# A hybrid decoder trunk: layer 0's last convolution chunk all on TensorE, the layer norm's mean a head later, the experts ranked by comparison, head work shared

**Trace summary.** The page is one execution under the profiler, slowest core; times in us unless marked ns, Lnnn a source line. Parts: engine busy times, 40 slices in busy tenths (PEclk is TensorE's granted clock), DMA queues, the critical chain, the costliest instruction groups (busy, mean ns, idle before and its releaser), DMA issues.

```text
span 1453.5 us, 18001 instructions
## 1 busy us (share of the span) xinstructions
PE 1420.7 (98%) x7384; PEld 1203.4 (83%) x7384; DVE 1143.2 (79%) x955; ACT 938.9 (65%) x840; POOL 71.2 (5%) x96
## 2 busy tenths in 40 slices
PE   7999999999999999999999999999999999999997
PEld 6977999988887788888888888888888888888885
DVE  5895555544756888888898898888888889888996
ACT  4434444334554677877777777787787777777774
POOL 6000000003001100000000000000000000001300
PEclk9999999999999999999999999999999999999999
DMA  8621555458633899999999999999999999999990
GB/s 275 220 64 59 163 185 174 176 180 314 239 136 124 315 412 402 381 405 376 368 387 379 376 377 383 386 362 394 375 375 398 375 382 367 384 387 363 410 349 31
DMA packets 156770, 443.54 MB, mean 305 GB/s; under 512 B 7840, under 2 KB 44920, under 8 KB 156680
## 3 DMA queue, kind: packets, MB, share of 16 engines
q1 hardware_dynamic: 152040, 425.47, 77.5%
q0 software_dynamic: 4496, 16.32, 2.9%
q10 hardware_dynamic: 144, 0.52, 0.1%
HBM read 427.02 MB, written 15.27 MB: 304 GB/s over the span
## 4 chain that ended last, share of the span: by engine, by line
PE 94%; DVE 3%; ACT 1%; issue 1%; DMA 1%; SPq 0%; POOL 0%; POOLq 0%; DVEq 0%; ACTq 0%
PE bank L1937 21%; PE bank L1917 14%; PE bank L1920 14%; PE bank L1913 14%; PE bank L1584 8%; PE bank L1586 8%; PE bank L1585 8%; PE bank L1949 2%; PE bank L1513 1%; PE bank L1695 1%; PE bank L1666 1%; DMA ring<-in_l_w_in_dram 1%; DVE l_w L1063 0%; PE bank L1881 0%; ACT l_w L771 0%
## 5 line engine op out<-in xcount | busy, mean ns | idle before, releaser
L1370 DVE TENSOR_TENSOR w_lo<-ring,w_hi 128x2048 fp32r<-128x2048 f32 x336 | 767.7, 2290 | 105.8 <-ACT w_hi L945 58.0
L945 ACT ACTIVATE w_hi<-ring 128x2048 fp32r<-128x2048 f32 x336 | 634.7, 1914 | 80.2 <-PE bank L1937 41.3
L1913 PE MATMUL bank<-w_hi,x_hi 128*128 128x512 f32 x896 | 244.6, 395 | 0.0
L1917 PE MATMUL bank<-w_hi,x_lo 128*128 128x512 f32 x896 | 240.1, 390 | 0.4 <-DVE x_lo L1428 0.4
L1920 PE MATMUL bank<-w_lo,x_hi 128*128 128x512 f32 x896 | 239.7, 389 | 0.0
L1063 DVE TENSOR_TENSOR l_w<-ring,l_w 128x2048 fp32r<-128x2048 f32 x62 | 142.2, 2294 | 115.3 <-ACT l_w L771 115.1
L1917 PEld LDWEIGHTS bank<-w_hi,x_lo 128*128 128x128 f32 x896 | 168.1, 188 | 36.7 <-DVE x_lo L1428 0.9
L1920 PEld LDWEIGHTS bank<-w_lo,x_hi 128*128 128x128 f32 x896 | 168.2, 188 | 35.3
L1913 PEld LDWEIGHTS bank<-w_hi,x_hi 128*128 128x128 f32 x896 | 164.5, 188 | 31.3
L771 ACT ACTIVATE l_w<-ring 128x2048 fp32r<-128x2048 f32 x62 | 118.5, 1913 | 68.0 <-PE bank L1584 54.7
L1584 PE MATMUL bank<-n_hi,l_w 128*128 128x256 f32 x544 | 152.7, 281 | 2.3 <-DVE n_lo L1055 1.1
(11 more groups left out here) (310 smaller groups left out, 1325.7 us busy)
## 6 DMA issues: line engine op xcount, KB each, us to landing
ring<-in_l_e_gate_dram SPq DMA_DIRECT2D x56, 2048.0 KB, 10.4
ring<-in_l_e_up_dram SPq DMA_DIRECT2D x56, 2048.0 KB, 10.5
ring<-in_l_e_down_dram SPq DMA_DIRECT2D x56, 2048.0 KB, 11.2
ring<-in_l_w_in_dram SPq DMA_DIRECT2D x12, 1024.0 KB, 8.1
ring<-in_l_w_gate_dram SPq DMA_DIRECT2D x11, 1024.0 KB, 5.3
ring<-in_l_w_up_dram SPq DMA_DIRECT2D x11, 1024.0 KB, 7.8
ring<-in_l_w_in_dram SPq DMA_DIRECT2D x5, 2048.0 KB, 9.1
ring<-in_l_w_down_dram SPq DMA_DIRECT2D x5, 2048.0 KB, 8.0
```

The costliest lines, as they stand in the source:

```text
L945: act.activation(split_view(w_hi, u), unit_view(s, u), ACT.Copy).then_inc(hi_ready, 1)
L1370: dve.tensor_tensor(split_view(w_lo, u), unit_view(s, u), split_view(w_hi, u).bitcast(F32), ALU.subtract).then_inc(lo_ready, 1)
L1913: pe.matmul(o, x_hi[:, k, :], w[0][:, kk, :], start=(k == 0), stop=False)
L1917: pe.matmul(o, x_lo[:, k, :], w[0][:, kk, :], start=False, stop=False)
```

**Timings so far.**

| | before |
|---|---|
| time, median of 3 runs | 1453.11 us (1453.04 to 1453.63) |
| the profiled execution, its own time | 1455.25 us |
| its span | 1453.5 us |
| TensorE busy | 1420.7 us (98%) |
| VectorE busy | 1143.2 us (79%) |
| ScalarE busy | 938.9 us (65%) |
| GpSimd busy | 71.2 us (5%) |
| chain that ended last | TensorE 94%, VectorE 3%, ScalarE 1% |

**Reference program.**

```
layer 0: h = rms_norm(x)
         A = forgetting attention, 8 heads x 64, over 256 tokens
         B = GLU -> causal depthwise conv, 512 channels, width 31
             -> LayerNorm over channels -> silu
         x += concat(A, B) @ w_out
         x += swiglu(rms_norm(x), d_ff 2816)
layer 1: x += (mLSTM, 8 heads x 128; rms_norm per head) @ w_out
         x += top-2-of-8 expert swiglu(rms_norm(x), d_ff 3584)
out = rms_norm(x)
```

**Change tried.**

- All 31 taps of the last chunk are made by TensorE, spread over seven heads, and VectorE's share falls from 107 taps to 93. ScalarE adds the bias in head 7 rather than 4. Of 36 `keep_busy` products among the heads one is left. The mean is made one turn later and waits for the bias.
- In layer 1's heads the scaling goes from VectorE to ScalarE and the variance from VectorE to GpSimd; a copy is dropped, as |nq| against the bound is made as max(nq, max(-nq, bound)).
- Ahead of norm 2 (layer 1's first) there are 15 `keep_busy` products rather than 6, and GpSimd's clearing of `hT` waits for the normed rows.
- The two experts are found by counting, for each expert, how many stand ahead of it, rather than by two searches for a maximum.
- In the last norm the second tile is multiplied by the gain before its scale is known, and then scaled half by VectorE and half by ScalarE.

```diff
-    PE_TAPS = 17
+    PE_TAPS = 31
...
+                if t == 1:
+                    sp.wait_ge(sq_done, TT * 5 + 1)
...
             zeros = hT[:, 0:4, :].rearrange("p a b -> p (a b)")
+            pool.wait_ge(xn_ready, 2 * 3)
             pool.memset(zeros, 0.0).then_inc(zeros_ready, 1)
...
             for h in range(H):
+                pool.wait_ge(hsq_ready, TT * h + TT)
+                pool.tensor_scalar(S3(32)[:, :, h], S3(31)[:, :, h], 1.0 / P, EPS, ALU.mult, ALU.add).then_inc(hvar_ready, 1)
                 pool.wait_ge(hvar_ready, h + 1)
...
-                if h == 4:
+                if h == 7:
                     act.wait_ge(conv_pe, 1)
                     act.activation(conv[:, NC4 - 1, :], ps[4][:, 0:T], ACT.Identity,
...
-            for h in range(H + 2):
+            for h in range(H + 3):
...
-                if h >= 2:
+                if h >= 3:
+                    act.wait_ge(hrstd_ready, h - 2)
+                    for t in range(TT):
+                        v = hc[:, t, (h - 3) * P:(h - 2) * P]
+                        act.activation(v, v, ACT.Copy, scale=S3(33)[:, t, h - 3:h - 2]).then_inc(hn_ready, 1)
+                if 2 <= h < H + 2:
...
+            act.wait_ge(moe_done, 5)
+            act.wait_ge(rstd_ready, TT * 4 + 2)
+            act.activation(xn[:, 1, 512:1024], xg_last[:, 512:1024], ACT.Copy, scale=ss[:, 2, 1:2]).then_inc(sq_done, 1)
...
-            LATE = (8, 8, 8, 8, 7, 7)
+            LATE = (5, 5, 5, 5, 5, 4, 3)
...
                 if h == 7:
                     dve.wait_ge(conv_tap, VECTOR_TAPS)
+                    dve.wait_ge(conv_biased, 1)
                     dve.wait_ge(ln_mean, 1)
...
-                    link(dve.tensor_copy(S3(22)[:, :, h], nq))
-                    link(dve.scalar_tensor_tensor(out=S3(23)[:, :, h], in0=S3(22)[:, :, h], scalar=-1.0, in1=S3(22)[:, :, h],
+                    link(dve.scalar_tensor_tensor(out=S3(23)[:, :, h], in0=nq, scalar=-1.0, in1=S3(21)[:, :, h],
                                                   op0=ALU.mult, op1=ALU.max))
-                    link(dve.tensor_tensor(S3(24)[:, :, h], S3(23)[:, :, h], S3(21)[:, :, h], ALU.max))
+                    link(dve.tensor_tensor(S3(24)[:, :, h], nq, S3(23)[:, :, h], ALU.max))
...
-                if 2 <= i < H + 2:
-                    h = i - 2
-                    dve.wait_ge(hsq_ready, TT * h + TT)
-                    dve.tensor_scalar(S3(32)[:, :, h], S3(31)[:, :, h], 1.0 / P, EPS, ALU.mult, ALU.add).then_inc(hvar_ready, 1)
-                if i >= 3:
-                    h = i - 3
-                    dve.wait_ge(hrstd_ready, h + 1)
-                    for t in range(TT):
-                        v = hc[:, t, h * P:(h + 1) * P]
-                        dve.tensor_scalar(v, v, S3(33)[:, t, h:h + 1], None, ALU.mult).then_inc(hn_ready, 1)
...
-            first_max(L, p1, oh1, ss[:, 5, :])
-            link(dve.scalar_tensor_tensor(out=S(l2), in0=S(oh1), scalar=NEG, in1=S(L), op0=ALU.mult, op1=ALU.add))
-            first_max(l2, p2, oh2, ss[:, 6, :])
-            dve.tensor_tensor(S(8), S(oh1), S(oh2), ALU.add).then_inc(mask_ready, 1)
+            link(dve.tensor_tensor(diffs, S3(L).unsqueeze(2).broadcast_to(order4), S3(L).unsqueeze(3).broadcast_to(order4), ALU.subtract))
+            for t in range(TT):
+                link(dve.scalar_tensor_tensor(out=ahead[:, t, :, :], in0=diffs[:, t, :, :], scalar=0.0, in1=earlier[:, :, :],
+                                              op0=ALU.is_equal, op1=ALU.mult))
+            link(dve.scalar_tensor_tensor(out=ahead, in0=diffs, scalar=0.0, in1=ahead, op0=ALU.is_gt, op1=ALU.add))
+            link(dve.tensor_reduce(S(p1).rearrange("p (t e) -> p t e", t=TT), ahead, AX_X, ALU.add))
+            dve.tensor_scalar(S(8), S(p1), 2.0, None, ALU.is_lt).then_inc(mask_ready, 1)
...
-            norm_scale(4)
+            norm_var(4, 0)
+            dve.wait_ge(moe_done, 4)
+            dve.tensor_tensor(xg_last, xres[:, 1, :], gfin[:, :], ALU.mult).then_inc(moe_done, 1)
+            norm_var(4, 1)
+            dve.wait_ge(rstd_ready, TT * 4 + 1)
+            dve.scalar_tensor_tensor(out=xn[:, 0, :], in0=xres[:, 0, :], scalar=ss[:, 2, 0:1], in1=gfin[:, :],
+                                     op0=ALU.mult, op1=ALU.mult).then_inc(fin_ready, 1)
+            dve.wait_ge(rstd_ready, TT * 4 + 2)
+            dve.wait_ge(moe_done, 5)
+            dve.tensor_scalar(xn[:, 1, 0:512], xg_last[:, 0:512], ss[:, 2, 1:2], None, ALU.mult).then_inc(fin_ready, 1)
...
-                        keep_busy(((6, 4), (0, 3))[i == 3][t], (0, 0, 0, 1)[i])
+                        keep_busy(((0, 0), (6, 4), (15, 4), (0, 3))[i][t], (0, 0, 0, 1)[i])
...
-                if i < 4:
-                    conv_by_diagonals(PE_TAPS * i // 4, PE_TAPS * (i + 1) // 4)
-                if i == 7:
+                if i < 7:
+                    conv_by_diagonals(PE_TAPS * i // 7, PE_TAPS * (i + 1) // 7)
+                if i == 8:
                     pe.wait_ge(conv_tap, VECTOR_TAPS)
+                    pe.wait_ge(conv_biased, 1)
...
-                if 1 <= i < 7:
-                    keep_busy(3 if i < 4 else 9, 3)
+                if i == 6:
+                    keep_busy(1, 3)
```

More of the change, by code:

```diff
@@ L162, in bass_hybrid_trunk @@
         slot_no = sb("slot_no", [P, CAP])
-        pick_order = sb("pick_order", [P, TT, NE])
         row_base = sb("row_base", [P, TT, NE])
+        earlier = sb("earlier", [P, NE, NE])
         picks = sb("picks", [P, 8, 2 * TT])
@@ L428, in bass_hybrid_trunk @@
         fin_ready = sem("fin_ready")
+        xg_last = ye[0:P, :]
         stored = sem("stored")
@@ L637, in _ @@
                       allow_small_or_imprecise_dtypes=True).then_inc(pool_chain, 1)
-            pool.iota(pick_order[:, :, :], pattern=[[0, TT], [-1, NE]], base=NE, channel_multiplier=0,
-                      allow_small_or_imprecise_dtypes=True).then_inc(pool_chain, 1)
             pool.memset(ident_b[:, :], 0.0).then_inc(pool_chain, 1)
@@ L642, in _ @@
                       allow_small_or_imprecise_dtypes=True).then_inc(pool_chain, 1)
-            pool.wait_ge(pool_chain, 13)
+            pool.wait_ge(pool_chain, 12)
             pool.affine_select(out=upper[:, :], in_=upper[:, :], compare_op=ALU.is_ge, fill=0.0, base=0,
@@ L654, in _ @@
             pool.memset(GT_split[:, :].bitcast(F32), 0.0).then_inc(pool_chain, 1)
-            pool.wait_ge(pool_chain, 16)
+            pool.wait_ge(pool_chain, 15)
             pool.affine_select(out=neg_sel[:, :, :], in_=neg_sel[:, :, :], compare_op=ALU.not_equal, fill=-1.0,
@@ L659, in _ @@
                                pattern=[[-1, P]], channel_multiplier=1).then_inc(const_ready, 1)
+            pool.memset(earlier[:, :, :], 1.0).then_inc(pool_chain, 1)
+            pool.wait_ge(pool_chain, 16)
+            pool.affine_select(out=earlier[:, :, :], in_=earlier[:, :, :], compare_op=ALU.is_ge, fill=0.0, base=-1,
+                               pattern=[[1, NE], [-1, NE]], channel_multiplier=0).then_inc(pool_chain, 1)
             def rstd_of_norm(i):
@@ L1103, in glu @@
                 if p == 0:
-                    dve.wait_ge(pool_chain, 11)
+                    dve.wait_ge(pool_chain, 10)
                 dve.wait_ge(sg_ready, p + 1)
@@ L1115, in conv_taps @@
                         j, c = n - 3 * TAPS + PE_TAPS, NC4 - 1
-                    if n == 3 * TAPS:
-                        dve.wait_ge(conv_biased, 1)
                     w = dww[:, j * NC4 + c:j * NC4 + c + 1]
@@ L1120, in conv_taps @@
                         dve.wait_ge(u_ready, 1 + c // 2)
-                    if j == 0:
-                        dve.tensor_scalar(conv[:, c, :], upad[:, c, 0:T], w, prm[:, C_DWB + c:C_DWB + c + 1],
+                    if j == 0 or n == 3 * TAPS:
+                        dve.tensor_scalar(conv[:, c, :], upad[:, c, j:j + T], w, prm[:, C_DWB + c:C_DWB + c + 1],
                                           ALU.mult, ALU.add).then_inc(conv_tap, 1)
@@ L1295, in _ @@
             dve.wait_ge(og_ready, 4)
-            for i in range(H + 3):
+            for i in range(H + 1):
                 if i < H:
@@ L1346, in _ @@
                 link(dve.tensor_scalar(S3(L)[:, t, :], ps[0][:, t * NE:(t + 1) * NE], ss[:, 2, t:t + 1], None, ALU.mult))
[L1348 to L1354, removed]
@@ L1356, in _ @@
-            first_max(L, p1, oh1, ss[:, 5, :])
-            link(dve.scalar_tensor_tensor(out=S(l2), in0=S(oh1), scalar=NEG, in1=S(L), op0=ALU.mult, op1=ALU.add))
-            first_max(l2, p2, oh2, ss[:, 6, :])
-            dve.tensor_tensor(S(8), S(oh1), S(oh2), ALU.add).then_inc(mask_ready, 1)
+            dve.wait_ge(pool_chain, 17)
+            order4 = [P, TT, NE, NE]
+            diffs = work[:, 0:TT * NE * NE].rearrange("p (t a b) -> p t a b", t=TT, a=NE)
+            ahead = work[:, TT * NE * NE:2 * TT * NE * NE].rearrange("p (t a b) -> p t a b", t=TT, a=NE)
@@ new lines, in _ @@
```

(10 more changed lines are left out.)

**Effect.** About level: a run takes 0.34% more time than it did.

| | before | after |
|---|---|---|
| time, median of 7 runs | 1453.11 us (1452.98 to 1454.48) | 1458.1 us (1455.85 to 1459.65) |
| the profiled execution, its own time | 1455.25 us | 1455.85 us |
| its span | 1453.5 us | 1454.1 us |
| TensorE busy | 1420.7 us (98%) | 1421.9 us (98%) |
| VectorE busy | 1143.2 us (79%) | 1131.6 us (78%) |

The change makes the kernel slower: the ratio is 1.0034, with a 95% interval of 1.0024 to 1.0045, about 5 us. Laid side by side, the two pages differ by 0.6 us and show nearly nothing of the loss.

A forecast was written before the change was run, and what follows sets the result against it. TensorE was taken to bound layer 0's heads, with the experts, two thirds of the time, untouched. The terms +0.7 - 1.2 + 0.4 - 0.6 - 0.6 = -1.3 us gave 1451.8 us, range 1449.6 to 1453.6.

The forecast's parts named there:

- The heads shrink by 1.8 us, and the late mean gives 2.5 back: Layer 0's heads: 14 more taps add 6.0 us, 35 fewer products take 7.8; mean's end to last values 2.5 later.
- Net there: 0.7 us slower: Layer 0's heads: about 1.8 us shorter, but the mean behind ScalarE's bias comes about 2.5 us later; net 0.7 slower.
- The 35 keep_busy products: Layer 0's heads: 35 products fewer, at 0.22 us each, take 7.8 us off TensorE.
- Ahead of layer 1, 1.2 us faster: Ahead of layer 1: more keep_busy products hold the clock and GpSimd no longer disturbs the norm; 1.2 us faster.
- Layer 1's heads, 0.4 us slower: Layer 1's heads: VectorE's period of about 2.26 us becomes a ScalarE loop of some 2.4; 0.4 us slower in all.
- The ranking, 0.6 us faster: Expert ranking: fewer links save 0.9 us on VectorE, but TensorE's ten keep_busy products end late enough to leave 0.6.
- The end, 0.6 us faster: Last norm: the second tile's 1.29 us pass becomes two halves of 0.4 to 0.6 us side by side; 0.6 faster.
- the later store: At the end: tile 0's store starts later, named within the step of 0.6 us faster.
- Its rival for slower: Layer 1's ScalarE loop at 2.7 us or more, late mean costing 2.5: 1456.2 us; slower by over 0.2%: chance 0.04.

**Why the prediction was wrong.**

**The main cause of the measured outcome.** The late mean leaves TensorE idle twice near the end of layer 0's heads, for 1.55 and 1.93 us, and its clock then falls to 1.2 GHz, in a varying place and for a varying time. With 15 keep_busy products (small products without use) in those two stretches and nothing else changed, the ratio to the kernel before was 0.9994, where that of the changed kernel was 1.0034, and 1.0018 when it was measured again. On the chip of the filled kernel (1452.83 us) the kernel before with layer 0's part of the change alone took 1458.55 us. With the mean moved back by one turn, and all 31 taps still on TensorE, spread over six heads, the ratio was 0.9981: 1451.8 us beside 1456.19 for the changed kernel on the same chip.

The time from the last product of head 7's scores to the first product of the output projection tells the wait and the clock apart. The four pairs of lines are the kernel before, the changed kernel with the stretches filled, the changed kernel, and a second profiled execution of the changed kernel.

```profile
115.09 0.28 PE L1670 MATMUL bank<-mask_qk,ident_b 128*128 128x256 bf16 x1
125.07 0.50 PE L1584 MATMUL bank<-l_w,c_hi 128*128 128x512 f32 x1 [0.68 <-DVE n_lo L1194]
```

```profile
111.92 0.28 PE L1690 MATMUL bank<-mask_qk,ident_b 128*128 128x256 bf16 x1
124.66 0.50 PE L1604 MATMUL bank<-l_w,c_hi 128*128 128x512 f32 x1 [0.68 <-DVE n_lo L1210]
```

```profile
111.78 0.28 PE L1690 MATMUL bank<-mask_qk,ident_b 128*128 128x256 bf16 x1
126.20 0.51 PE L1604 MATMUL bank<-l_w,c_hi 128*128 128x512 f32 x1 [0.68 <-DVE n_lo L1210]
```

```profile
113.61 0.28 PE L1690 MATMUL bank<-mask_qk,ident_b 128*128 128x256 bf16 x1
130.79 0.50 PE L1604 MATMUL bank<-l_w,c_hi 128*128 128x512 f32 x1 [0.43 <-DVE n_lo L1210]
```

That is 9.98 us before, 12.74 with the stretches filled, and 14.42 and 17.18 in the two executions of the changed kernel. So the wait costs 2.76 us there, and the clock 1.7 us more in one execution and 4.4 in the other.

**The heads shrink by 1.8 us, and the late mean gives 2.5 back: right as long as the clock stays up.** At full clock head 7's last score product came 1.77 us earlier with the stretches filled (111.92 us) than with layer 0's part of the change taken out (113.69). The wait cost 2.76 us, so the net loss at full clock was 1.0 us, for 0.7 in the forecast.

**The step that failed is "Net there: 0.7 us slower".** The prediction found that the mean moves behind ScalarE's bias and priced the delay, but it charged TensorE's idle time at its own length. It never asked what the clock does after it, and the clock cost up to 4.4 us more. It did argue with the clock in its next step, ahead of layer 1, so the mechanism was in hand and was left out where it hurt. The 35 keep_busy products counted as 7.8 us saved. With taps in their place they could go without a loss, as the kernel with the early mean shows. But none was put into the two new gaps.

**Ahead of layer 1, 1.2 us faster: right.** From the first transpose to the first product behind the norm it was 4.71 us before and 3.74 after: 0.97 us. The second tile's transposes took 1.04 us and not 1.91. The gain goes with the clock. Both profiled kernels with 6 keep_busy products here fell (0.59 from 344 to 348 us before; 0.83 and 0.74 from 344 to 352 us with layer 0's part alone, where it was 5.28 us). None of the six profiled executions with 15 did, and each took 3.74 or 3.75 us. What GpSimd's later clearing adds isn't shown, as no run changed it alone.

**Layer 1's heads, 0.4 us slower: wrong in sign.** ScalarE's loop did run at 2.38 us from head to head where it was steady (exponentials at 435.80 and 438.18 us). But VectorE's products with the decay for heads 3 to 7 followed each other after 2.24, 2.23, 2.57 and 2.24 us before and after 2.03, 2.39, 3.09 and 1.77 us with the fill: 9.28 us either way. The last of them stood 2.64 us ahead of the output projection before and 2.18 after, and the first heads gained 0.2 us. From VectorE's first product with the decay to the output projection it was 17.08 us before and 16.41 with the fill: 0.7 us faster. With the sharing of these heads alone put back it was 17.07 again (432.95 to 450.02 us). In the first profile of the changed kernel it was 17.33 us, as the clock fell there (0.57 from 444 to 448 us).

**The ranking, 0.6 us faster: right.** From the router's first product to the first expert's it was 14.64 us before (473.84 to 488.48) and 13.85 after (474.61 to 488.46), 0.8 us.

**The end, 0.6 us faster: wrong.** From the first of the last products to the end of the span it was 11.51 us before (1441.99 to 1453.5) and 11.79 after (1442.31 to 1454.1). The early product with the gain (1.23 us on VectorE, two operands in SBUF) runs while GpSimd makes the power, and that power then holds the chain for 1.56 us, as the chain of after shows, in place of 0.58. The timeline of after:

```profile
1446.74 1.23 DVE L1515 TENSOR_TENSOR ye<-xres,gfin 128x1024 f32<-128x1024 f32 x1
1446.86 2.08 POOL L670 TENSOR_TENSOR ss<-ss,minus_half 128x1 f32<-128x1 f32 x2 [79.97 <-DVE ss L1054]
...
1448.44 1.28 DVE L1518 SCALAR_TENSOR_TENSOR xn<-xres,ss,gfin 128x1024 f32<-128x1024 f32 x1 [0.36 <-POOL ss L670]
...
1449.64 0.48 DVE L1522 TENSOR_SCALAR xn<-ye,ss 128x512 f32<-128x512 f32 x1
1449.75 0.84 SPq L621 DMA_DIRECT2D out_dram<-xn  x2
```

VectorE ends 0.66 us earlier, counted from the first of the last products (7.81 us, not 8.47). But the first tile's store goes out 0.96 us later (7.44, not 6.48), and the two stores of 512 KB now run together, where they ran one after the other. The prediction had named the later store and gave it no price.

**The forecast as a whole.** The steps sum to what an execution at full clock does: -1.3 us forecast, and -1.2 from the steps as measured (+1.0 - 1.0 - 0.7 - 0.8 + 0.3). The kernel with the stretches filled had a median 1.5 us below the kernel before. That this sum fits so well is in part luck: layer 1's heads came out 1.1 us better than forecast and the end 0.9 us worse. The range of 4 us had no room for the clock behind the late mean. Its rival for slower was another: a ScalarE loop of 2.7 us or more a head, on top of the late mean's full 2.5 us, and the loop ran at 2.38.

**What to carry to other kernels.**

When work moves behind another engine's result, look for the idle time that this makes on TensorE and price the clock behind it, not only its length; the products that follow may run at half speed for some microseconds. A gap that can't be closed may be filled: 15 products without use in time that was idle anyway brought the ratio from 1.0034 to 0.9994. Where the median of several runs and one profile disagree by more than the change is worth, take the granted clock of all runs first, as one profile shows where the clock fell in one execution, and perhaps not the dear place. The kernel before has such falls too.

**What the runs showed of the hardware.**

The same two idle stretches gave different losses in executions of the same code: a single fall behind the second one (0.57 from 120 to 124 us), or one behind each (0.60 and 0.50). Over whole executions the mean granted clock was 0.997 or more in all 33 runs of three kernels without the long gaps (stretches filled, early mean, layer 0's part taken out) and in 39 of 44 runs of the kernel before beside them. It was 0.996 or less in 16 of 18 runs of the changed kernel, down to 0.992 at 1460.81 us.

A single short gap can go either way. Behind one of 0.99 us the kernel with the early mean fell in its profile (0.86, then 0.72, from 116 to 124 us); behind one of 0.96 us the kernel before stayed at 1.00. Ahead of layer 0's heads TensorE is idle for 0.89 us in all eight profiled executions, and in two of them the clock fell behind it: 0.63 from 80 to 84 us in the kernel before, 0.71 in the second profile of the changed kernel.

GpSimd's power of one column took 0.58 us beside an idle VectorE. It held the chain for 1.56 us when it started 0.12 us after a VectorE product of two SBUF operands (1446.86 and 1446.74 us). The next power, which started 0.05 us ahead of another such VectorE instruction (1448.39 and 1448.44 us), took 0.54. The Trainium skill, "GPSIMD Engine Reference", section "Specifications", says that GpSimd shares its SBUF interfaces with VectorE and contends with VectorE instructions that have two SBUF inputs. The trace agrees for the first power, 0.58 against 1.56 us.

GpSimd's 31 diagonal matrices kept it busy from 13.98 to 50.1 us (36.08 us) in place of 13.71 us for 17, and cost nothing: the heads start at 79.44 us, and at 79.34 before.
